# AdaLN modulation pairs moved from down1, q, k and Fourier stages into up_00; context rows two per half block

**Trace summary.** The page is one execution under the profiler, slowest core; times in us unless marked ns, Lnnn a source line. Parts: engine busy times, 40 slices in busy tenths (PEclk is TensorE's granted clock), DMA queues, the critical chain, the costliest instruction groups (busy, mean ns, idle before and its releaser), DMA issues.

```text
span 2635.5 us, 42374 instructions
## 1 busy us (share of the span) xinstructions
PE 2554.5 (97%) x14916; PEld 2226.8 (84%) x14916; DVE 1384.1 (53%) x3132; ACT 1080.9 (41%) x1959; POOL 1307.2 (50%) x654
## 2 busy tenths in 40 slices
PE   7999999989999999999999999999999999999999
PEld 7969999988888889777788888888888888889998
DVE  3665655565556652455476555665554453645321
ACT  4465467443323342266434222342222342465443
POOL 4617768744444443233344444444444453456786
PEclk8999989989999999999999999999999999999999
DMA  6716645734444452121234444544444452324564
GB/s 200 232 57 220 212 139 182 214 110 162 145 137 141 147 172 96 33 81 48 89 104 144 143 143 129 167 136 144 143 138 120 141 174 89 104 82 147 171 193 126
DMA packets 414311, 365.88 MB, mean 139 GB/s; under 512 B 7532, under 2 KB 412606, under 8 KB 414192
## 3 DMA queue, kind: packets, MB, share of 16 engines
q1 hardware_dynamic: 411752, 359.14, 43.4%
q10 hardware_dynamic: 2440, 5.16, 0.6%
HBM read 363.19 MB, written 1.08 MB: 138 GB/s over the span
## 4 chain that ended last, share of the span: by engine, by line
PE 79%; POOL 8%; issue 7%; DVE 3%; ACT 2%; DMA 0%; POOLq 0%; SPq 0%; ACTq 0%; DVEq 0%
PE bank L1995 67%; POOL w_lo L802 8%; PE bank L2527 2%; PE bank L2081 1%; PE bank L2567 1%; PE bank L2082 1%; PE bank L2086 1%; PE bank L2471 1%; DVE stat L1903 1%; PE bank L2181 1%; ACT w_hi L852 1%; PE bank L2463 1%; PE bank L2207 1%; PE bank L2208 0%; PE bank L2212 0%
## 5 line engine op out<-in xcount | busy, mean ns | idle before, releaser
L802 POOL TENSOR_TENSOR w_lo<-raw,w_hi 128x1024 fp32r<-128x1024 f32 (+3 forms) x558 | 1211.8, 2185 | 1153.8 <-ACT w_hi L852 1153.4
L852 ACT ACTIVATE w_hi<-raw 128x1024 fp32r<-128x1024 f32 (+3 forms) x558 | 533.9, 974 | 1020.4 <-PE bank L1995 840.2
L1995 PE MATMUL bank<-u_hi,w_hi 128*128 128x512 f32 (+1 forms) x2456 | 834.5, 340 | 5.1 <-ACT q L1085 1.7
L1995 PE MATMUL bank<-u_lo,w_hi 128*128 128x512 f32 (+1 forms) x2456 | 828.9, 337 | 0.0
L1995 PE MATMUL bank<-u_hi,w_lo 128*128 128x512 f32 (+1 forms) x2456 | 828.9, 337 | 0.0
L1995 PEld LDWEIGHTS bank<-u_hi,w_hi 128*128 128x128 f32 x2456 | 467.4, 190 | 76.2 <-issue 24.2
L1995 PEld LDWEIGHTS bank<-u_hi,w_lo 128*128 128x128 f32 x2456 | 467.3, 190 | 49.0
L1995 PEld LDWEIGHTS bank<-u_lo,w_hi 128*128 128x128 f32 x2456 | 467.6, 190 | 48.2
L1521 DVE SCALAR_TENSOR_TENSOR bank<-mod_raw,cond,bank 128x256 f32<-128x256 f32 x1008 | 401.4, 485 | 0.0
L1995 PE MATMUL bank<-hid_hi,w_hi 128*128 128x512 f32 (+1 forms) x880 | 306.7, 349 | 11.2 <-POOL w_lo L802 11.1
L1995 PE MATMUL bank<-hid_lo,w_hi 128*128 128x512 f32 (+1 forms) x880 | 305.9, 348 | 0.0
(11 more groups left out here) (274 smaller groups left out, 3343.5 us busy)
## 6 DMA issues: line engine op xcount, KB each, us to landing
raw<-in_ffn_w_in SPq DMA_DIRECT2D x88, 1024.0 KB, 5.1
mod_raw<-in_w_mod SPq DMA_DIRECT2D x144, 512.0 KB, 4.5
raw<-in_w_in SPq DMA_DIRECT2D x67, 1024.0 KB, 5.1
raw<-in_ffn_w_out SPq DMA_DIRECT2D x56, 704.0 KB, 4.7
raw<-in_w_ffn_up SPq DMA_DIRECT2D x22, 1024.0 KB, 5.1
raw<-in_w_attn_out SPq DMA_DIRECT2D x8, 1024.0 KB, 5.2
raw<-in_w_o SPq DMA_DIRECT2D x8, 1024.0 KB, 5.0
raw<-in_w_ffn_down SPq DMA_DIRECT2D x8, 704.0 KB, 6.3
```

What stands on the lines that cost most here:

```text
L802: pool.tensor_tensor(st.half(t, w_lo[slot]), st.half(t, block), st.half(t, w_hi[slot]).bitcast(f32), ALU.subtract).then_inc(lo_ready, 1)
L852: act.activation(st.half(t, w_hi[(st.first + c) % 2]), st.half(t, raw_of(st, n)), ACT.Copy).then_inc(hi_ready, 1)
L1995: ins = pe.matmul(dst, s, v, start=first and n == 0, stop=final and n == 2)
```

**Old kernel.**

| | before |
|---|---|
| time, median of 3 runs (lowest to highest) | 2639.09 us (2635.36 to 2639.74) |
| profiled execution, time / span | 2637.4 us / 2635.5 us |
| TensorE busy | 97% of the span |
| VectorE, ScalarE, GpSimd busy | 53%, 41%, 50% |
| TensorE's share of the chain that ended last | 79% |
| GpSimd's share of it | 8% |
| 466 to 541 us: TensorE busy, granted clock | 64.42 of 75.00 us, 0.97 |
| 592 to 801 us: TensorE busy, VectorE busy, granted clock | 209.00, 111.89 of 209.00 us, 1.00 |
| `w_mod` loads | 144 of 512 KB, 4.5 us from issue to landing |
| `ffn_w_in` loads | 88 of 1024 KB, 5.1 us |

**Computes.**

```python
D_MODEL, SEQ, CTX_LEN, D_FF, N_MOD = 1024, 256, 256, 2816, 9

def adaln_mod(cond, w_mod, b_mod):
    m = jax.nn.silu(cond) @ w_mod + b_mod          # w_mod: 1024 x 9216
    return m.reshape(cond.shape[:-1] + (N_MOD, D_MODEL))

def modulate(x, m, i):
    return x * (1 + m[:, 3 * i + 1][:, None]) + m[:, 3 * i][:, None]

def ffn_sublayer(x, m, i, g, w_in, w_out):
    u = modulate(rms_norm(x, g), m, i)
    a, b = jnp.split(u @ w_in, 2, axis=-1)
    return x + 0.5 * m[:, 3 * i + 2][:, None] * ((jax.nn.silu(a) * b) @ w_out)

# first block ends in
    u = causal_depthwise_conv(h @ w_ffn_up, ffn_conv_w, ffn_conv_b)      # up1
    u_gate, u_val = jnp.split(u, 2, axis=-1)
    x = x + rmsnorm((gelu(u_gate) * u_val) @ w_ffn_down, norm_ffn_post)  # down1

# second block, each layer l (x_lat and x_ctx alike)
    m_lat, m_ctx = adaln_mod(c, w_mod[l], b_mod[l]), adaln_mod(c_ctx, w_mod[l], b_mod[l])
    x = ffn_sublayer(x, m, 0, ...)                 # up_l0, down_l0
    u = modulate(rms_norm(x, norm_g[l, 1]), m, 1)
    p = u @ w_in[l]                                # q, k, v, Fourier part f, gates
    x = x + m[:, 5] * mixer(p)
    x = ffn_sublayer(x, m, 2, ...)                 # up_l1, down_l1
```

**Change tried.** The three pairs of down1, the pair of q_0, the two of k_0 and the one of f_0 are no longer computed there; up_00 takes two pairs in each of its bodies 1 to 10, and down_00 one in each of its four bodies. The order of pairs stays. In up_00 the queue loads one pair after each weight block. ScalarE makes two context rows ahead of each half split in the last body of down1, where it made four ahead of each whole one.

```diff
@@ -265,8 +265,7 @@
     norm("n_ffn", TO_U)
     gemm("up1", pairs(a["w_ffn_up"][0]), 22)
     plan.add("mod_00", turn=1, b7=1)
-    gemm("down1", down(a["w_ffn_down"][0]), 16, per=4, kt=DOWN_KT, cols=P, banks=(0, 1), mod=1,
-         mod_bodies=range(3), acc=2, ring=4)
+    gemm("down1", down(a["w_ffn_down"][0]), 16, per=4, kt=DOWN_KT, cols=P, banks=(0, 1), acc=2, ring=4)
     plan.add("ctx_norm", diag=1, bc=1, xn=KD, u=KD)
     norm("n_ffn_post", TO_X, summed=True)
     for l in range(LAYERS):
@@ -278,15 +277,15 @@
             first = {}
         else:
             first = late_norm(f"n0_{l}")
-        gemm(f"up_{l}0", pairs(a["ffn_w_in_2"][l, 0]), 22, mod=1, mod_bodies=range(1, 11), banks=(0, 1), **first)
+        gemm(f"up_{l}0", pairs(a["ffn_w_in_2"][l, 0]), 22, mod=1 if last else 2, mod_bodies=range(1, 11), banks=(0, 1), **first)
         plan.add(f"mod_{l}1", turn=1, b7=1)
         gemm(f"down_{l}0", down(a["ffn_w_out_2"][l, 0]), 16, per=4, kt=DOWN_KT, cols=P, banks=(0, 1),
-             mod=1 if last else 2, acc=2, whole=True, shift=(f"n1_{l}", halves))
+             mod=1, acc=2, whole=True, shift=(f"n1_{l}", halves))
         first = late_norm(f"n1_{l}", passes=2 * KD // halves)
-        gemm(f"q_{l}", cols(w, 0), 4, mod=0 if last else 1, mod_bodies=range(1, 2), **first)
-        gemm(f"k_{l}", cols(w, 1024), 4, mod=1)
+        gemm(f"q_{l}", cols(w, 0), 4, **first)
+        gemm(f"k_{l}", cols(w, 1024), 4, mod=1 if last else 0)
         gemm(f"f_{l}", cols(w, 3072), 2, gpb=halves, banks=(0, 2) if last else (0, 1, 2, 3),
-             mod=1, token_major=True)
+             mod=1 if last else 0, token_major=True)
 
         plan.add(f"rope_{l}")
         plan.add(f"four_{l}", b5=4 * halves)
@@ -777,7 +776,7 @@
                     sp.wait_ge(mod_step, old.shift_step + KD * old.shift_halves)
                 if st.bodies == 2:
                     body(st, 1)
-                elif st.mod == 2 or st.name == "down1":
+                elif st.mod == 2:
                     with sp.Fori(1, st.bodies - 1) as i:
                         body(st, i)
                     body(st, st.bodies - 1)
@@ -950,9 +949,9 @@
 
                 def body(i, final):
                     for c in range(st.per):
-                        if final and beside is not None:
-                            beside(c)
                         for t in range(2):
+                            if final and beside is not None:
+                                beside(c, t)
                             done = 2 * c + t if st.per == 2 else c // 2
                             due = st.per == 2 or (c % 2 == 1 and t == 1)
                             last = final and c == st.per - 1 and t == 1
@@ -1217,9 +1216,9 @@
                         act.activation(bank[4 + t][:, 0:S], work[:, t, 0:S], ACT.Gelu_apprx_tanh).then_inc(gelu_ready, 1)
 
             gemm("up1", conv_tiles, table=ACT.Gelu_apprx_tanh)
-            def context_rows(c):
-
-                for k in range(4 * c, 4 * c + 4 if c < 2 else 0):
+            def context_rows(c, t):
+
+                for k in range(4 * c + 2 * t, 4 * c + 2 * t + 2 if c < 2 else 0):
                     act.wait_ge(xn_ready, plan.at("ctx_norm", "xn") + k + 1)
                     act.activation(u_hi[:, k, 0:S], normed(k)[:, 0:S], ACT.Identity, bias=mod[:, k, CTX:CTX + 1]).then_inc(u_part, 1)
 
@@ -1580,16 +1579,12 @@
                     if final and beside is not None:
                         beside()
                     for t in range(st.acc):
-                        if st.per == 4 and name != "down1":
+                        if st.per == 4:
                             for pair, step in pairs[t:t + 1]:
                                 mod_pair(st, pair, step)
                         if final and st.whole and t == (0 if st.per == 2 else 1):
                             shift_products(st.shift)
                         tile(st, i, t, final)
-                    if name == "down1":
-                        for pair, step in pairs:
-                            mod_pair(st, pair, step)
-
                 if st.bodies == 2:
                     body(0, False)
                 else:
```

**Effect.** About level: a run takes 0.47% less time than it did.

The changed kernel took 2627.32 us (median of 6 runs, 2623.95 to 2629.04) against 2639.41 us for the kernel before on the same chip (6 runs, 2635.36 to 2642.37). The ratio is 0.9953, with a 95% interval of 0.9941 to 0.9965: 12.1 us less, between 9 and 16. The span of the profiled execution fell from 2635.5 to 2624.6 us. Two of the executions behind the medians further down ran at a mean granted clock of 0.75 and 0.84, where all others had 0.985 or more, and the ratios leave them out: 3160.63 us with the pairs moved and the rows four ahead, and 2835.39 us of the kernel before beside it.

The account below looks back on a forecast made before the run. The prediction took TensorE to set the time in down1, except where split weights run late. Its terms, 11 + 2.3 - 1, gave about 12 us off 2639.1: 2627 us, range 2621 to 2635.

Parts of the forecast that it names:

- The long wait: down1: TensorE's 7.6 us wait for w_lo, as VectorE finishes the third body's modulation pair before starting the context rows.
- The two short waits: down1: TensorE's waits for w_lo behind late strips, 3.5 us together, as the queue holds at a pair's buffer.
- Size of the gain in down1: down1: 10 to 11 us of the 11.1 us of waits go, and 2.3 us more from the clock.
- the low clock: After the long wait in down1, 78 matmuls take 149 ns each against 120 ns: 2.3 us more to gain.
- The context rows: Last body of down1: rows start about 7.9 us earlier, and ScalarE meets only two of them before each split.
- The stages behind: down_00, q, k and f lose pairs too, but TensorE runs through them without waiting, so nothing comes back.
- The price in up_00: up_00, the only place that can pay: 0 to 2 us for the stage, 1 us in the sum.
- weight blocks are asked for far enough ahead: up_00: blocks must wait in the queue for a pair's buffer, but early requests keep the price at 0 to 2 us.
- VectorE's two pairs did fit: up_00: two evacuations and two pairs need 20.4 us of VectorE's 21.76 us between bodies, fitting by 1.4 us.
- The feared case: up_00: pair loads and 1 MB blocks hold each other up, 2 us on each of ten bodies, 2647 us; slower 0.06.

**Why the prediction was right in its sum and too low in one price.**

The measured cause is the three modulation pairs in down1. They held up the split weights of that stage in two separate ways, and both ended with the pairs. With VectorE's work for the third pair alone taken out of down1, the stretch from down1's modulation to the norm of up_00 was 9.03 us shorter; with the strips alone asked for ahead of the pair loads, it was 4.92 us shorter. Together that is 13.95 us, and the change shortened the stretch by 13.88 us, each read from one profiled execution. Over the whole kernel the first gained 4.3 us, with 2.50 us paid in up_00, and the second 5.5 us, between medians.

- **The long wait.** The prediction said that VectorE's third pair delays the context rows, ScalarE stops there, and the splits behind it come late: 7.6 us. That was right. What it didn't see is that the place is not special. With that pair computed behind the rows, still in down1's last body, TensorE's long wait vanished in down1, but one of 5.70 us appeared at up_00's first block, because the pair now delayed the last copies of y, and the kernel took 2639.13 us, as before. Only with VectorE's work for it moved out of that body did the long wait go without coming back.
- **The two short waits.** The prediction laid them to the queue, which holds back down1's weight strips while it waits for a pair's buffer. With the order in the queue changed and the pairs left in place, both vanished and the long one stayed at 7.5 us. That was right too.
- **Size of the gain in down1.** Forecast were 10 to 11 us of waits and 2.3 us for the low clock behind the long one, some 13 us; the stretch lost 13.88 us.
- **The context rows.** The prediction counted the two rows ahead of each split along with the earlier start. They are not needed: with the pairs moved and four rows ahead as before, the kernel took 2626.07 us, and the stretch was as short to 0.13 us. Alone, they gave 2637.38 against 2638.31 us, which is not resolved.
- **The stages behind.** That the pairs of down_00, q, k and f give nothing back was right: from the start of down_00 to v_0 it is 236.45 us before, 236.46 after, and 236.45 with ten pairs moved to up_00 and down1 untouched. TensorE does wait once there, 1.2 us for VectorE at the norm behind down_00, but for no pair, and it waits as long after the change.
- **The price in up_00, the mis-sized term.** Forecast were 0 to 2 us, 1 us in the sum; it was 2.73 us, and 2.38 us with up_00 doubled alone. The step that failed is that weight blocks are asked for far enough ahead. VectorE's two pairs did fit, as forecast. But the in-order queue now stood from 547.18 to 579.57 us at the buffer of up_00's second pair, and the weight block behind it was asked for 26.9 us into the stretch from up_00's norm on, where it had been 17.6 us before. It then landed 7.9 us after it was asked for, where the blocks of the whole kernel had a median of 5.1 us; the 512 KB loads of the pairs were asked for just ahead of it and behind it. With only one extra pair, computed by VectorE behind up_00's first body, the queue stood at the same place and the same gap was there (1.74 us against 1.67), so doubling every body is not what makes it. That an earlier request for the block would close it was not tried. TensorE's weight load shows four gaps in up_00, 1.67, 0.60, 0.36 and 0.44 us, 3.07 us in all. TensorE's own rows show only 1.4 us of them. The Trainium skill, Perfetto Trace Analysis, Tensor Engine Instruction (MATMUL, LD_WEIGHTS), says that the end of a matmul is estimated, not observed; the trace fits, as records of 0.39 us in up_00 begin 0.23 us apart, and so a short gap is partly covered by the modelled end of the matmul ahead of it.

The gain in down1 was 0.6 us more and the price 1.7 us more than forecast, so the two stages together gave 11.15 us where 12 were expected. The measured 12.1 us has an interval of 9 to 16 us, so the close agreement of 2627.3 with 2627.0 us is partly luck. The feared case, in which two pairs do not fit and each body pays 2 us, didn't come: the gaps came at the head of four blocks, and between them TensorE ran on.

**What to carry to other kernels.**

Side work on a free engine costs nothing only where no other engine's in-order program waits for that engine in the same stretch; where one did, here, moving the work to another place in the same loop body only moved the wait, and it had to leave the body. An in-order queue that waits at one transfer's buffer holds every transfer behind it, so what is needed first should be issued ahead of what must wait; here that alone shortened down1 with its norms by 4.92 of the 13.88 us without moving any work. When work is moved to a stage with room, check the room of the queue as well as that of the engine.

**What the runs showed of the hardware.**

A 1 MB weight block asked for between two pair loads landed 7.9 us later, against a median of 5.1 us over the kernel; in the stretch from 580 to 640 us after the change, the median for such blocks was 7.7 us. The granted clock in the first 12 us from up_00's norm on was 0.86 in five of the traces and 0.72 in the three of the kernels with down1's third pair computed in up_00, with it computed behind the context rows, and with the strips asked for ahead of the pair loads, with the same matmuls behind the same norm. In the last two, up_00 with its norm took 1.31 and 1.04 us longer, with no pair added to it and, with the strips first, no new wait to show for it. What decides between the two was not tested.
